# Loop order of three-pass fp32 products: the kind of pass outside, the k blocks inside

## The chip, the cores and the metric

The kernel runs on one NeuronCore of one Trainium2 chip. The metric is the device time of one execution in microseconds (us). TensorE does the matrix products, VectorE (DVE), ScalarE (ACT) and GpSimd (POOL) the elementwise work, and SyncE (SP) issues most of the transfers. A weight load (LDWEIGHTS) and the matmul that uses it are two rows of the trace, under PEld and PE.

## The reference, cut to what matters

One step of a single decoder layer on 1024 prompt tokens and 8 sampled tokens, all in float32:

```python
xn = rmsnorm(x, ln1_g)
u, v, q, k, va, ga, gb = split(xn @ w_in)          # 1024 x 5632
a = gelu(u) * (tril(sgu_w) @ rmsnorm(gelu(v)) + sgu_b)
b = sliding_window_attention(q, k, va)             # 16 heads, window 128
h = sigmoid(ga) * (a @ w_oa) + sigmoid(gb) * (b @ w_ob)
x = x + h @ w_out
x = x + square(relu(rmsnorm(x, ln2_g) @ w_up)) @ w_down
y = rmsnorm(x, lnf_g)
```

Each large product sums over 1024 rows of a weight matrix; a block of 128 of these rows is called k here.

## The kernel before, in words

Every large product is made of float32r numbers in three passes. An operand is split into a high part (rounded to float32r, by ScalarE at L771) and a low part (the rest, by VectorE), and a product is w_hi·x_hi + w_hi·x_lo + w_lo·x_hi. Each pass is one matmul for a k block, and all of them add into the same bank of PSUM.

**First stage, until about 362 us.** `bank()` (L1522 to L1535) fills one bank: 8 k blocks, three passes each, with 344 columns of tokens. It makes most of the projections q, k and v of the attention and g_b, with the weights `w_hi` and `w_lo` and the inputs `xn_hi` and `xn_lo`. `filler` and `gate_bank` call it, the latter at times with half of the k blocks (`ks`). All of its waits stand ahead of its first matmul. Between these banks stand the attention's short matmuls: scores (L1600), transposes (L1520) and values (L1618).

**Second stage, from about 362 us to the end.** The remaining 14 matrix products of 1032 x 1024 x 1024 are done by a scheme with seven half-size products each in place of eight (Strassen's, in Winograd's form), 98 in all. They are counted `n = 7 * g + i`: `g` is the matrix product (0 to 13), `i` the half-size one (0 to 6). `product(g, i, p)` does one of the four 128-row output blocks `p` of a half-size product: for both token halves `b` (258 columns each, one PSUM bank each) it runs over 4 k blocks (`MH`), with three passes each, 24 matmuls. A half-size product is thus 96 matmuls, and there are 9408 in the trace at L1788.

The inputs of half-size product n lie in `xp_hi[n % 2]` and `xp_lo[n % 2]`, two k blocks of which are written at a time: ScalarE writes a half of `xp_hi`, then VectorE the same half of `xp_lo` (L1278, 1.23 us), and this raises `xp_split`. TensorE waits for the first half at the first matmul of a product, and for the second half (`xp_split` at least 2n + 2) ahead of the first matmul on k = 2. Two more waits stand ahead of each block `p`: for the split weights (`wp_split`, at even `p`) and for the results of the product before having left the banks (`moved`). VectorE does its work in an order that is written out by hand: in each half of a product it moves results, splits the next weights, finishes outputs that are complete, and splits the next inputs.

Of the kernel before, what the change touches and what calls it, by code (L numbers as in the profile page):

```python
# [34 lines left out]
def build_trunk(nc, x_prompt, x_sample, cache_k, cache_v, ln1_g, w_in, sgu_norm_g, sgu_w, sgu_b,  # L35
# [58 lines left out]
    with ExitStack() as ctx:  # L94
# [9 lines left out]
        def place(name, shape, dt, offset):  # L104
            return nc.alloc_sbuf_tensor_at(name, shape, dt, offset=offset)
# [10 lines left out]
        xn_hi = place("xn_hi", [P, KT, T], F32R, r_0)  # L116
        xn_lo = place("xn_lo", [P, KT, T], F32R, r_0b)
# [49 lines left out]
        w_hi = place("w_hi", [P, 2, KT, P], F32R, r_whi)  # L167
        w_lo = place("w_lo", [P, 2, KT, P], F32R, r_wlo)
# [5 lines left out]
        MH = KT // 2  # L174
# [59 lines left out]
        def bank_of(n):  # L234

            return ps[:, n % NT if n != NT + 1 else 4, 0:TN]
# [12 lines left out]
        def sem(name):  # L249
            return ctx.enter_context(nc.semaphore(name))  # L250
# [45 lines left out]
        xp_hi_ready, xp_split = sem("xp_hi_ready"), sem("xp_split")  # L296
# [52 lines left out]
        def moved(g, i, p):  # L349

            sums = sum(e < g for e in adds_up)
            if g in adds_up:
                return out_v, 12 * (g - sums) + 28 * sums + 4 * i + p + 1
            if i in (0, 2, 3, 4):
                return out_a, 16 * (g - sums) + 4 * (0, 2, 3, 4).index(i) + p + 1
            return out_v, 12 * (g - sums) + 28 * sums + 4 * (1, 5, 6).index(i) + p + 1
# [1159 lines left out]
        def _(pe):  # L1516
# [5 lines left out]
            def bank(j, n, s, b, ready=None, ks=range(KT)):  # L1522

                if b == 0:
                    pe.wait_ge(w_split, j + 3)
                if ready is not None:
                    pe.wait_ge(xn_done, ready)
                if n is not None:
                    pe.wait_ge(bank_free, n + 1)
                for k in ks:  # L1530
                    for p, (w, x) in enumerate(((w_hi, xn_hi), (w_hi, xn_lo), (w_lo, xn_hi))):
                        last = mm(ps[:, b, 0:TN] if n is None else bank_of(n), w[:, s, k, :], x[:, k, b * TN:(b + 1) * TN],  # L1532
                                  start=(k == 0 and p == 0), stop=(k == KT - 1 and p == 2))
                if k == KT - 1:
                    last.then_inc(bank_done if b < NT - 1 else job_done, 1)  # L1535
# [26 lines left out]
            for t in range(NTOK):  # L1562
                r = ROWS[t]
                pe.wait_ge(x_in[t], 16)
                if t >= 2:
                    pe.wait_ge(xt_moved, t - 1)
                    pe.wait_ge(xt_moved_v, t - 1)
                for k in range(KT):
                    last = turn(turned(t)[:, k, 0:r], x_stage[0:r, t, k * P:(k + 1) * P], r)
                last.then_inc(xt_done, 1)  # L1570
                if t >= 2:
                    spread(t - 2)
                for e in {4: (0,), 5: (1, 2), 6: (3,), 7: (4,), 8: (5,)}.get(t, ()):
                    keys_values(e)
                if t >= 7:
                    bank(1, 3, 1, 0, ready=3, ks=range((t - 7) * KT // 2, (t - 6) * KT // 2))
            spread(NTOK - 2)
            pe.wait_ge(xt_moved, 8)
            pe.wait_ge(xt_moved_v, 8)
            keys_values(6)  # L1580
            bank(1, 4, 1, 1, ready=6, ks=range(KT // 2))
            spread(NTOK - 1)
            keys_values(7)
            keys_values(8)
            bank(1, 4, 1, 1, ks=range(KT // 2, KT))
            pe.wait_ge(xt_moved, NTOK)
            pe.wait_ge(xt_moved_v, NTOK)
# [45 lines left out]
            for u in range(NU):  # L1633
                g, b = u // NBLK, u % NBLK
# [35 lines left out]
            for n in range(NB // 2 + 1):  # L1670
# [8 lines left out]
                if n >= 1:  # L1679
                    pe.wait_ge(dk_moved, n)  # L1680
                    for m in range(4):
                        b = 2 * (n - 1) + m // 2
# [87 lines left out]
            def product(g, i, p):  # L1770

                n = 7 * g + i
                if p % 2 == 0:
                    pe.wait_ge(wp_split, 2 * n + p // 2 + 1)
                if n > 0:
                    pe.wait_ge(*(moved(g, i - 1, p) if i > 0 else moved(g - 1, 6, p)))
                if n == 0 and p == 2:
                    pe.wait_ge(wt_ready, 1)
                if n == 7 * G_U:
                    pe.wait_ge(*((vn_ready, NTOK) if p < 2 else (mix_ready, NTOK)))  # L1780
                passes = ((wp_hi, xp_hi), (wp_hi, xp_lo), (wp_lo, xp_hi))
                first = i in (0, 1, 5)
                for b in range(2):
                    for k in range(MH):
                        if p == 0 and b == 0 and k % 2 == 0:
                            pe.wait_ge(xp_split, 2 * n + k // 2 + 1)
                        for m, (w, x) in enumerate(passes):
                            last = mm(ps[:, 2 * p + b, 0:HN], w[:, (2 * n + p // 2) % 2, k, p % 2 * P:(p % 2 + 1) * P],  # L1788
                                      x[n % 2][:, k, b * HN:(b + 1) * HN], start=(first and k == 0 and m == 0),
                                      stop=(k == MH - 1 and m == 2), skip_group_check=not first)  # L1790
                last.then_inc(prod_done, 1)
# [12 lines left out]
            for n in range(7 * NM):  # L1804
                for p in range(4):
                    if n == 7 * NM - 1 and p == 3:
                        turn_y(0)
                        turn_y(1)
                    if n == 7 * G_UP + 1 and p == 3:
                        pe.wait_ge(var_ready, 1)  # L1810
                    product(n // 7, n % 7, p)
                    if n == 7 * G_V + 6 and p == 1:
                        sums_v(0)
                    if n == 7 * G_V + 6 and p == 2:
                        turn_v(0)
                    if n == 7 * G_V + 6 and p == 3:
                        turn_v(1)
                        for t in range(NTOK):
                            mix_v(t)
                            if t == 2:  # L1820
                                sums_v(1)
                            if t + 2 < NTOK:
                                turn_v(t + 2)
                    if n == 7 * G_UP + 1 and p == 1:
                        pe.wait_ge(*moved(G_UP, 0, 3))
                        sums(6).then_inc(ss_ready, 1)
# [32 lines left out]
```

## Time and profile before

| | |
|---|---|
| time, median of 3 runs | 1535.7 us (1535.64 to 1535.91) |
| span of the profiled execution | 1535.4 us, from its first to its last instruction |
| what lies around that span | 0.3 us, the median less the span |
| TensorE busy | 1519.2 us, 99% of the span |
| VectorE busy | 1074.5 us, 70% |
| ScalarE busy | 764.5 us, 50% |
| GpSimd busy | 192.5 us, 13% |
| matmuls and weight loads | 12186 of each |

The busy time of an engine is the time in which at least one of its instructions was under way. Matmuls overlap: one of 258 columns lasts 0.28 us from its start to its end, but the next begins 0.12 us after it. The distance from start to start is called the pitch below, and it is the pitch that adds up to the time.

### The profile page before, as it was taken

What the parts mean: (1) busy time and instruction counts of PE and PEld (TensorE: products, weight loads), DVE (VectorE), ACT (ScalarE), POOL (GpSimd) and SP (SyncE); (2) the same over time, 40 slices, a digit from 0 to 9 for tenths busy, and PEclk for the clock granted to TensorE, in tenths of its full rate; (3) what the DMA queues carried; (4) which work ended last, traced back from release to release, by engine and by line L of the source; (5) the groups of instructions that cost most, each with busy time, mean ns of one, the idle gap of its engine ahead of it and who ended that gap; (6) DMA issues with size and microseconds to landing.
All of it is one profiled execution on the core that took longest, in us unless ns stands there. A gap on an engine that the chain in (4) does not pass through costs nothing.

```text
span 1535.4 us, 28799 instructions
## 1 busy us (share of the span) xinstructions
PE 1519.2 (99%) x12186; PEld 1491.0 (97%) x12186; DVE 1074.5 (70%) x1445; ACT 764.5 (50%) x1153; POOL 192.5 (13%) x195
## 2 busy tenths in 40 slices
PE   8999999999999999999999999999999999999998
PEld 7988989999999999999999999999999999999997
DVE  7676565315686786857688777867697669776975
ACT  6565555425536645565434745335543454335533
POOL 7132232100000410000010300000000000000001
PEclk9999999999999999999999999999999999999999
DMA  9611011317695344545697376454544545454512
GB/s 252 204 58 30 29 31 30 97 42 199 196 302 153 100 111 111 148 121 145 152 234 200 103 149 168 111 155 95 163 111 143 133 138 138 131 135 115 157 28 111
DMA packets 109495, 200.65 MB, mean 131 GB/s; under 512 B 19696, under 2 KB 47344, under 8 KB 102040
## 3 DMA queue, kind: packets, MB, share of 16 engines
q1 hardware_dynamic: 92008, 128.74, 25.4%
q0 software_dynamic: 9840, 62.94, 21.3%
q10 hardware_dynamic: 7520, 7.14, 1.5%
q8 instruction: 96, 1.57, 0.4%
q14 instruction: 31, 0.25, 0.0%
HBM read 121.81 MB, written 19.30 MB: 92 GB/s over the span
## 4 chain that ended last, share of the span: by engine, by line
PE 96%; DVE 2%; issue 0%; DMA 0%; ACT 0%; POOL 0%; SPq 0%; DVEq 0%
PE ps L1788 73%; PE ps L1532 14%; PE ps L1520 3%; PE ps L1618 2%; PE ps L1600 2%; PE ps L1558 1%; PE ps L1766 1%; DVE y_t L1509 1%; DMA x_stage<-in_x_prompt 0%; DVE k_lo L1132 0%; POOL prob L630 0%; PE ps L1684 0%; PE ps L1706 0%; PE ps L1540 0%; DVE prob L1156 0%
## 5 line engine op out<-in xcount | busy, mean ns | idle before, releaser
L1788 PE MATMUL ps<-xp_lo,wp_hi 128*128 128x258 f32 x3136 | 888.9, 283 | 0.0
L1788 PE MATMUL ps<-xp_hi,wp_hi 128*128 128x258 f32 x3136 | 886.1, 283 | 0.8 <-ACT gate_b L771 0.5
L1788 PE MATMUL ps<-xp_hi,wp_lo 128*128 128x258 f32 x3136 | 882.8, 282 | 0.0
L1788 PEld LDWEIGHTS ps<-xp_hi,wp_hi 128*128 128x128 f32 x3136 | 593.9, 189 | 1.5 <-ACT gate_b L771 0.8
L1788 PEld LDWEIGHTS ps<-xp_hi,wp_lo 128*128 128x128 f32 x3136 | 593.6, 189 | 0.0
L1788 PEld LDWEIGHTS ps<-xp_lo,wp_hi 128*128 128x128 f32 x3136 | 591.7, 189 | 0.0
L771 ACT ACTIVATE wp_hi<-wbuf 128x1024 fp32r<-128x1024 f32 x196 | 208.0, 1061 | 530.1 <-PE ps L1788 529.9
L1272 DVE TENSOR_TENSOR wp_lo<-wbuf,wp_hi 128x1024 fp32r<-128x1024 f32 x196 | 244.3, 1246 | 155.0 <-ACT wp_hi L771 155.0
L1532 PE MATMUL ps<-xn_hi,w_hi 128*128 128x344 f32 x456 | 150.7, 331 | 0.0
L1532 PE MATMUL ps<-xn_hi,w_lo 128*128 128x344 f32 x456 | 145.6, 319 | 0.0
L1532 PE MATMUL ps<-xn_lo,w_hi 128*128 128x344 f32 x456 | 145.6, 319 | 0.0
L1294 DVE TENSOR_TENSOR res<-res,ps 128x516 f32<-128x516 f32 x140 | 95.2, 688 | 67.4 <-PE ps L1788 67.2
L1278 DVE TENSOR_TENSOR xp_lo<-t,xp_hi 128x1032 fp32r<-128x1032 f32 x82 | 100.9, 1231 | 31.8 <-ACT xp_hi L771 31.8
L1532 PEld LDWEIGHTS ps<-xn_hi,w_hi 128*128 128x128 f32 x456 | 85.7, 188 | 12.7 <-issue 12.1
L771 ACT ACTIVATE xp_hi<-t 128x1032 fp32r<-128x1032 f32 x82 | 87.0, 1061 | 1.8 <-DVE t L1372 1.8
L1532 PEld LDWEIGHTS ps<-xn_lo,w_hi 128*128 128x128 f32 x456 | 85.7, 188 | 0.0
L1532 PEld LDWEIGHTS ps<-xn_hi,w_lo 128*128 128x128 f32 x456 | 85.7, 188 | 0.0
L630 POOL TENSOR_TENSOR prob<-prob,rden 128x1024 f32<-128x1024 f32 (+1 forms) x32 | 57.3, 1789 | 171.9 <-DVE rden L1163 171.9
L844 ACT ACTIVATE prob<-prob,nmax 128x257 f32<-128x257 f32 (+1 forms) x128 | 62.0, 487 | 25.6 <-DVE nmax L1156 25.6
L1278 DVE TENSOR_TENSOR xp_lo<-r_f,xp_hi 128x1032 fp32r<-128x1032 f32 x48 | 58.9, 1226 | 0.0
L1084 DVE TENSOR_TENSOR w_lo<-raw,w_hi 128x1024 fp32r<-128x1024 f32 x19 | 35.2, 1853 | 33.0 <-ACT w_hi L771 32.9
L665 POOL DMA_DIRECT2D wbuf<-wbuf x14 | 12.5, 891 | 353.2 <-DMA wbuf<-in_w_down 127.7
(208 smaller groups left out, 1579.5 us busy)
## 6 DMA issues: line engine op xcount, KB each, us to landing
wbuf<-wbuf POOLq DMA_DIRECT2D x57, 1024.0 KB, 7.5
wbuf<-in_w_up SPq DMA_DIRECT2D x24, 1024.0 KB, 5.2
wbuf<-in_w_down SPq DMA_DIRECT2D x24, 1024.0 KB, 5.1
wbuf<-in_w_in SPq DMA_DIRECT2D x18, 1024.0 KB, 5.5
raw<-in_w_in SPq DMA_DIRECT2D x38, 256.0 KB, 3.3
wbuf<-in_w_ob SPq DMA_DIRECT2D x6, 1024.0 KB, 7.9
wbuf<-in_w_oa SPq DMA_DIRECT2D x6, 1024.0 KB, 4.9
wbuf<-in_w_out SPq DMA_DIRECT2D x6, 1024.0 KB, 6.9
```

The lines of the kernel that those rows point to most:

```text
L630: nc.gpsimd.tensor_tensor(p, p, rden[:, slot, :].unsqueeze(2).to_broadcast([P, HPG, 2 * P - lo]), ALU.mult).then_inc(probs_ready, 1)
L771: return nc.scalar.activation(dst, src, ACT.Copy)
L844: last = nc.scalar.activation(s_, s_, ACT.Exp, scale=-1.0, bias=nmax[:, slot, h:h + 1], accum_out=den[:, slot, h:h + 1])
L1084: tt(w_lo[:, s], raw[:, s], w_hi[:, s].bitcast(F32), ALU.subtract).then_inc(w_split, 1)
L1272: tt(wp_lo[:, h % 2], w_source(g, i, q), wp_hi[:, h % 2].bitcast(F32), ALU.subtract).then_inc(wp_split, 1)
L1278: tt(xp_lo[n % 2][:, two, :], x_source(n // 7, n % 7, half), xp_hi[n % 2][:, two, :].bitcast(F32), ALU.subtract).then_inc(xp_split, 1)
L1294: tt(slot, slot, banks(p), ALU.subtract if minus else ALU.add).then_inc(out_v, 1)
L1520: return nc.tensor.transpose(out, in_, ident[0:r, 0:r])
L1532: last = mm(ps[:, b, 0:TN] if n is None else bank_of(n), w[:, s, k, :], x[:, k, b * TN:(b + 1) * TN], start=(k == 0 and p == 0), stop=(k = ...
L1600: last = mm(ps[:, 3 + 2 * slot + h // 2, c + lo:c + 2 * P], q_st[par][:, h, b * P:(b + 1) * P], k_[:, keys], start=(n == 0), stop=(n == 1))
L1618: last = mm(ps[odd * HD:(odd + 1) * HD, 7, 0:2 * P], v_dup[par][:, b - 1 + kb, :], p_t[:, kb, :, :].rearrange("p (t r) q -> p r t q", r=2) ...
L1788: last = mm(ps[:, 2 * p + b, 0:HN], w[:, (2 * n + p // 2) % 2, k, p % 2 * P:(p % 2 + 1) * P], x[n % 2][:, k, b * HN:(b + 1) * HN], start=( ...
```

## The change

In `bank()` and in `product()` the loop over the three kinds of passes is put outside the loop over the k blocks. The matmuls, their operands, their bank and their number stay as they were; all hi·hi blocks of a bank come first, then all w_hi·x_lo, then all w_lo·x_hi. In `product()` the wait for the second half of the inputs keeps its place ahead of the first matmul on k = 2.

```diff
@@ bank()
-                for k in ks:
-                    for p, (w, x) in enumerate(((w_hi, xn_hi), (w_hi, xn_lo), (w_lo, xn_hi))):
+                for p, (w, x) in enumerate(((w_hi, xn_hi), (w_hi, xn_lo), (w_lo, xn_hi))):
+                    for k in ks:
                         last = mm(ps[:, b, 0:TN] if n is None else bank_of(n), w[:, s, k, :], x[:, k, b * TN:(b + 1) * TN],
                                   start=(k == 0 and p == 0), stop=(k == KT - 1 and p == 2))
@@ product()
                 for b in range(2):
-                    for k in range(MH):
-                        if p == 0 and b == 0 and k % 2 == 0:
-                            pe.wait_ge(xp_split, 2 * n + k // 2 + 1)
-                        for m, (w, x) in enumerate(passes):
+                    for m, (w, x) in enumerate(passes):
+                        for k in range(MH):
+                            if p == 0 and b == 0 and m == 0 and k % 2 == 0:
+                                pe.wait_ge(xp_split, 2 * n + k // 2 + 1)
                             last = mm(ps[:, 2 * p + b, 0:HN], w[:, (2 * n + p // 2) % 2, k, p % 2 * P:(p % 2 + 1) * P],
                                       x[n % 2][:, k, b * HN:(b + 1) * HN], start=(first and k == 0 and m == 0),
                                       stop=(k == MH - 1 and m == 2), skip_group_check=not first)
```

On TensorE, this is the start of half-size product n = 7 (g = 1, i = 0) before; the first three rows end the product ahead of it, and a wait stands in brackets at the instruction that it holds back:

```order
L1788 MATMUL ps<-xp_hi_135,wp_hi 128x258
L1788 MATMUL ps<-xp_lo_137,wp_hi 128x258
L1788 MATMUL ps<-xp_hi_135,wp_lo 128x258
L1788 MATMUL ps<-xp_hi_136,wp_hi 128x258 [waits xp_split,out_v,wp_split]
L1788 MATMUL ps<-xp_lo_138,wp_hi 128x258
L1788 MATMUL ps<-xp_hi_136,wp_lo 128x258
L1788 MATMUL ps<-xp_hi_136,wp_hi 128x258
L1788 MATMUL ps<-xp_lo_138,wp_hi 128x258
L1788 MATMUL ps<-xp_hi_136,wp_lo 128x258
L1788 MATMUL ps<-xp_hi_136,wp_hi 128x258 [waits xp_split]
```

The second wait for `xp_split` stands ahead of the seventh matmul of the product. And this is the same place after the change, where x4 stands for four matmuls in a row, on k = 0 to 3:

```order
L1788 MATMUL ps<-xp_hi_135,wp_lo 128x258 x4
L1788 MATMUL ps<-xp_hi_136,wp_hi 128x258 [waits xp_split,out_v,wp_split]
L1788 MATMUL ps<-xp_hi_136,wp_hi 128x258
L1788 MATMUL ps<-xp_hi_136,wp_hi 128x258 [waits xp_split]
L1788 MATMUL ps<-xp_hi_136,wp_hi 128x258
L1788 MATMUL ps<-xp_lo_138,wp_hi 128x258 x4
L1788 MATMUL ps<-xp_hi_136,wp_lo 128x258 x4
```

The same wait now holds back the third matmul: four matmuls that stood ahead of it stand behind it.

In the first stage the rows of TensorE for a half bank (`ks` of 4 blocks) read like this after the change, where before three single rows repeated four times; the waits are at the first matmul in both:

```order
L1532 MATMUL ps<-xn_hi,w_hi 128x344 [waits bank_free,xn_done,w_split]
L1532 MATMUL ps<-xn_hi,w_hi 128x344 x3
L1532 MATMUL ps<-xn_lo,w_hi 128x344 x4
L1532 MATMUL ps<-xn_hi,w_lo 128x344 x4
```

No wait moves here; only the order of the twelve matmuls does.

## Rows read from the trace of the kernel before

**Rows 1.** The page, busy time by engine: busy us, share of the span, instructions.

```profile
PE 1519.2 (99%) x12186; PEld 1491.0 (97%) x12186; DVE 1074.5 (70%) x1445; ACT 764.5 (50%) x1153; POOL 192.5 (13%) x195
```

**Rows 2.** The page, the chain that ended last: shares of the span by engine.

```profile
PE 96%; DVE 2%; issue 0%; DMA 0%; ACT 0%; POOL 0%; SPq 0%; DVEq 0%
```

**Rows 3.** Who TensorE waited for: us in total, times, longest us.

```profile
PE ps L1788 <- ACT gate_b L771: 0.5, 1, 0.5
...
PE ps L1788 <- DVE xp_lo L1278: 0.2, 1, 0.2
```

**Rows 4.** The page, groups: count, busy us, mean ns of one, idle before it.

```profile
L1788 PE MATMUL ps<-xp_lo,wp_hi 128*128 128x258 f32 x3136 | 888.9, 283 | 0.0
L1788 PE MATMUL ps<-xp_hi,wp_hi 128*128 128x258 f32 x3136 | 886.1, 283 | 0.8 <-ACT gate_b L771 0.5
L1788 PE MATMUL ps<-xp_hi,wp_lo 128*128 128x258 f32 x3136 | 882.8, 282 | 0.0
...
L1532 PE MATMUL ps<-xn_hi,w_hi 128*128 128x344 f32 x456 | 150.7, 331 | 0.0
```

**Rows 5.** The timeline, first matmuls of half-size products 51, 52 and 53: start, duration.

```profile
978.26 0.28 PE L1788 MATMUL ps<-xp_hi,wp_hi 128*128 128x258 f32 x1
...
989.75 0.28 PE L1788 MATMUL ps<-xp_hi,wp_hi 128*128 128x258 f32 x1
...
1001.26 0.28 PE L1788 MATMUL ps<-xp_hi,wp_hi 128*128 128x258 f32 x1
```

**Rows 6.** The timeline in a bank of the first stage: two matmuls 13 pitches apart.

```profile
100.45 0.32 PE L1532 MATMUL ps<-xn_lo,w_hi 128*128 128x344 f32 x1
...
102.49 0.32 PE L1532 MATMUL ps<-xn_hi,w_lo 128*128 128x344 f32 x1
```

**Rows 7.** The timeline, start of half-size product 7; idle before in brackets.

```profile
443.03 1.23 DVE L1278 TENSOR_TENSOR xp_lo<-xn,xp_hi 128x1032 fp32r<-128x1032 f32 x1
...
443.26 0.36 PE L1788 MATMUL ps<-xp_hi,wp_hi 128*128 128x258 f32 x1 [0.17 <-DVE xp_lo L1278]
...
443.93 0.28 PE L1788 MATMUL ps<-xp_hi,wp_lo 128*128 128x258 f32 x1
...
444.31 0.19 PEld L1788 LDWEIGHTS ps<-xp_hi,wp_hi 128*128 128x128 f32 x1 [0.31 <-DVE xp_lo L1278]
444.31 0.39 PE L1788 MATMUL ps<-xp_hi,wp_hi 128*128 128x258 f32 x1
...
444.53 0.29 PE L1788 MATMUL ps<-xp_lo,wp_hi 128*128 128x258 f32 x1
```

**Rows 8.** The timeline, second input half and third matmul, of products 49, 91 and 42.

```profile
954.23 1.23 DVE L1278 TENSOR_TENSOR xp_lo<-r_f,xp_hi 128x1032 fp32r<-128x1032 f32 x1
...
955.50 0.28 PE L1788 MATMUL ps<-xp_hi,wp_lo 128*128 128x258 f32 x1
...
1437.22 1.23 DVE L1278 TENSOR_TENSOR xp_lo<-r_f,xp_hi 128x1032 fp32r<-128x1032 f32 x1
...
1438.49 0.28 PE L1788 MATMUL ps<-xp_hi,wp_lo 128*128 128x258 f32 x1
...
867.93 3.46 DVE L1278 TENSOR_TENSOR xp_lo<-xf,xp_hi 128x1032 fp32r<-128x1032 f32 x1
...
871.48 0.28 PE L1788 MATMUL ps<-xp_hi,wp_lo 128*128 128x258 f32 x1
```

**Rows 9.** Windows behind the column sums (PE busy, granted clock, DMA), and the timeline there.

```profile
890.00:891.00 1.00, 1.00 (x9) 0.78 0.00 0
891.00:892.00 1.00, 1.00 (x7) 0.50 0.00 0
...
893.00:895.00 2.00, 2.00 (x16) 0.76 0.74 104
...
891.09 0.42 PE L1788 MATMUL ps<-xp_hi,wp_hi 128*128 128x258 f32 x1
...
891.73 0.42 PE L1788 MATMUL ps<-xp_hi,wp_hi 128*128 128x258 f32 x1
```

## The prediction

> **What bounds the kernel now.** I read the page's busy times first, then the chain that ended last, then the waits of TensorE, and at last the timeline at single matmuls. TensorE is busy for 1519.2 of 1535.4 us, and VectorE, the next, for 70% [rows 1]. The chain that ended last runs through TensorE for 96% [rows 2]. In the second stage TensorE hardly waits: of its two entries at L1788 one is 0.5 us at the stage's start and the other 0.2 us on VectorE's xp_lo [rows 3]. So the time is the number of matmuls times their pitch, plus what little TensorE stands. The change leaves the number alone; it can act on the pitch and on when TensorE must wait.
>
> **The pitch now.** The mean duration of a matmul (283 ns) is no price, since matmuls overlap. Half-size product 51 takes 989.75 - 978.26 = 11.49 us for its 96 matmuls and product 52 takes 11.51 us [rows 5]: 119.7 and 119.9 ns a matmul, 119.8 in the mean. 258 columns at 2.4 GHz are 107.5 ns, so 12.3 ns of each pitch are something else. In the first stage 13 pitches take 2.04 us [rows 6], 156.9 ns each, where 344 columns at 2.4 GHz are 143.3 ns: 13.6 ns over. These excesses are 9408 x 12.3 ns = 116 us and 1368 x 13.6 ns = 19 us in all, and an order that removed or raised them would be seen at once.
>
> **What the change does to the pitch: nothing, by my choice.** Before, the three kinds of neighbours are: hi·hi to w_hi·x_lo (same weights, other input tile), to w_lo·x_hi (both change), and to the next k block. If one of these kinds were dear, the group that it follows would stand out. The three groups of L1788 last 283, 283 and 282 ns in the mean over 3136 each [rows 4], though in one the following weights are the same tile and in the two others not. After the change nine of twelve neighbours stay in the same three tiles and step by one k block; I have no row of exactly that kind at 258 columns, so I bound it. The nearest rows are the two products: the same order with the inputs in another place of memory gives 11.49 or 11.51 us [rows 5], which is 0.2 ns a matmul. Taken both ways over 9408 + 1368 = 10776 matmuls this is 2.2 us less or 2.2 us more. I take 0 and keep both ends, as the difference can have either sign.
>
> Weights are loaded for each matmul, 12186 loads for 12186 matmuls [rows 1]: the pair that shares its weights today gets nothing for it, and breaking it up costs nothing. The Trainium skill, in "TensorE: Matmul & The Clock Gate", section "Step-by-step: what each phase is for", says that the separate load lets one load the weights once and multiply many times; by that the old order would save one load in three, and the new order lose it. The trace does not agree that anything is saved here, by the equal counts just named.
>
> **What it does to the waits.** The wait for the second half of the inputs moves from the seventh matmul of a product to the third, 4 x 0.12 = 0.48 us earlier. It is behind the first matmul, so the first half's wait, those for the weights and those for the banks stay where they were, and nothing on another engine moves by itself. Queued behind the waiting matmul is the rest of the product, and VectorE and ScalarE wait for its results.
>
> - *Product 7 (g = 1, i = 0)*, the one that waits today. xp_lo ends at 443.03 + 1.23 = 444.26, the sixth matmul starts at 443.93, and the seventh at 444.31 [rows 7]. After the change the third waits for the same moment, and 94 matmuls instead of 90 remain: 4 x 0.12 = **0.48 us** more. The cost of starting again is in both.
> - *Products in which the half is only just in time.* In product 49 xp_lo ends at 955.46 and the third matmul starts at 955.50; in product 91 at 1438.45 and 1438.49 [rows 8]. By the timeline the same stands at the start of products 35, 63 and 77, five in all with 0.04 us to spare. Product 42 has 871.39 and 871.48, 0.09 us [rows 8]. A matmul held back starts 0.05 us after the end of xp_lo, with its weight load at the same moment, and the pitch behind it is 0.22 us instead of 0.12 [rows 7]: a stop costs 0.10 us, even a tiny one, since the load can't run ahead. The five cost 0.01 + 0.10 = 0.11 us each, 0.55 us; product 42 between 0 and 0.1, I take 0.05. Together **0.6 us**; the lower bound is 0 (the semaphore is there before the load is wanted), the upper 6 x 0.15 = 0.9 us.
> - *All others* have their second half over 0.7 us ahead of the third matmul, more than the 0.48 us by which the wait moves. If VectorE were 0.7 us later everywhere, each of the 98 would pay.
>
> In `bank()` all waits are ahead of the first matmul, so no term comes from there.
>
> **The sum.** 1535.4 (span) + 0.48 + 0.6 = 1536.5 us; the profiled execution lies 0.3 us below the median of the runs, so 1536.8 us is the forecast. A difference under 0.2%, 3.1 us, can't be told from none by a measurement of this kernel; this is one. The own range of this case is 1535.7 + 0.5 - 2.2 = 1534.0 to 1535.7 + 0.5 + 0.9 + 2.2 = 1539.3.
>
> **Rivals.**
> - *The pitch rises (slower).* In the new order two passes in a row read neighbouring blocks of one tile, and each product is 24 runs of four. If that costs 0.5 ns of pitch, 10776 x 0.5 = 5.4 us come on top: 1542.2 us. It decides from about 0.2 ns up (1.1 + 2.2 = 3.3 us). For it: products 51 and 52 differ although only the place of the inputs does [rows 5], so a fraction of a ns does hang on addresses. Against: the three kinds of neighbours cost alike [rows 4]. 0.16.
> - *The pitch falls a little (faster).* The same mechanism with the other sign, 0.5 ns: 1536.8 - 5.4 = 1531.4 us. It must give more than 0.4 ns to pass the bound, since the waits cost first. 0.09.
> - *The excess is the price of changing tiles.* Then it goes at nine of twelve neighbours: 9408 x 12.3 ns x 0.75 = 87 us and, at seven of eight neighbours or fewer, some 16 us in the first stage: about 1434 us. For it: at half the clock the excess is gone. From 891.09 to 891.73 three matmuls start, 0.213 us each, and 258 columns at 1.2 GHz are 0.215 us, with a granted clock of 0.50 [rows 9]; so the full pitch is bound by something slower than the array. Against: that something is the same for three unlike kinds of neighbours. 0.03.
>
> The Trainium skill, in "TensorE: Matmul & The Clock Gate", section "Back-to-back issue gap", gives a pitch of the columns at 2.4 GHz plus 2.5 ns, 110.0 and 145.8 ns here; the trace has 119.8 and 156.9. If the new order reached the page's figures, the time would be 1536.8 - 9408 x 9.8 ns - 1368 x 11.1 ns = 1429 us, an estimate from that page, close to the last rival.
>
> - *The clock falls elsewhere.* Behind the short column sums the granted clock is half for a while: 0.78 in the mean from 890 to 891, 0.50 from 891 to 892, 0.76 from 893 to 895 [rows 9]; with 0.50 from 892 to 893 between them these are 0.44 + 1 + 1 + 0.96 = 3.4 us at half the clock. At pitch 0.213 instead of 0.12 they cost 3.4 x (1 - 0.12 / 0.213) = 1.5 us. Should the new order meet it or miss it differently, 1.5 us go or come; this changes no verdict and lies within the range.
>
> **How the numbers follow.** Forecast 0.72, slower pitch 0.16, slightly faster pitch 0.09, excess gone 0.03. Of the forecast's 0.72, 0.04 lie above 1538.8, the bound of "slower". So faster 0.12, same 0.68, slower 0.20. The range goes from 1532.0 to 1541.5 us: it holds the forecast's own range and about half of each small rival, and leaves out the large gain.
>
> **What would show it.** In the changed profile: half-size products in the steady part of 11.49 and 11.51 us, within 0.02; the three groups of L1788 at 282 to 284 ns; in product 7 a wait of about 0.8 us ahead of the third matmul, starting again near 444.3, and all later work 0.48 us late; at the starts of products 35, 49, 63, 77 and 91 a pitch of about 0.2 us behind the third matmul. Wrong would be a product that takes 11.45 or 11.55 us throughout: then the order of k and of the passes is itself a price, and the sum above misses it.

## The result and the profile after

The changed kernel takes 1538.9 us in the median (16 runs), and the kernel before, run on the same chips, 1535.8 us: a ratio of 1.0019, 95% interval 1.0012 to 1.0026. That is 3.1 us slower. By the ratio it is just inside the 0.2% (3.1 us) that the prediction called no change, and the interval reaches to both sides of this bound. Of the 16 executions of either kernel 4 lie some 1.5 us above the others, which is about what the stretch at half the clock in the next paragraph costs.

The spans hide half of it: 1537.0 us after, 1535.4 before. The profiled execution of before had 3.4 us at half the clock [rows 9], worth 1.5 us (without the column sums its half-size product 43 takes 13.10 us; in e1, which is the same code there, with the full clock, 11.60). The one of after has no such stretch. Here is its window over the same column sums (us, PE busy, granted clock, DMA):

```profile
884.00:900.00 16.00, 16.00 (x137) 1.00 0.63 80
```

So the spans to compare are 1537.0 and 1533.9, and 3.2 us is what has to be found in the trace.

TensorE's waits in the changed kernel (us, times, longest) now have three entries on xp_lo, the longest 1.0 us; before it was one of 0.2 us [rows 3]:

```profile
PE ps L1520 <- DMA x_stage<-in_x_prompt: 4.9, 2, 4.6
PE ps L1788 <- DVE xp_lo L1278: 1.7, 3, 1.0
```

On the page the matmuls of L1788 last 282 ns in each group, where [rows 4] have 283, 283 and 282; only their busy times shrank, since a group's matmuls now overlap one another and overlapped time is counted once:

```profile
L1788 PE MATMUL ps<-xp_hi,wp_hi 128*128 128x258 f32 x3136 | 503.7, 282 | 2.3 <-DVE xp_lo L1278 1.7
L1788 PE MATMUL ps<-xp_hi,wp_lo 128*128 128x258 f32 x3136 | 503.2, 282 | 0.0
L1788 PE MATMUL ps<-xp_lo,wp_hi 128*128 128x258 f32 x3136 | 502.2, 282 | 0.0
```

**The pitch.** The first matmuls of half-size products 51, 52 and 53 (start, duration), to set against [rows 5]:

```profile
979.81 0.29 PE L1788 MATMUL ps<-xp_hi,wp_hi 128*128 128x258 f32 x1
...
991.32 0.28 PE L1788 MATMUL ps<-xp_hi,wp_hi 128*128 128x258 f32 x1
...
1002.79 0.29 PE L1788 MATMUL ps<-xp_hi,wp_hi 128*128 128x258 f32 x1
```

Odd products take 11.51 us (11.49 before), even ones 11.47 us (11.51 before). Both moved, in opposite ways. To the nanosecond, from the starts of all products, a pair takes 11.515 + 11.472 = 22.987 us and took 11.490 + 11.510 = 23.000; over 49 pairs this is 0.6 us less.

In the first stage it went the other way. Here are pieces of the chain that ended last (start, us, what), first of the kernel after, then of the one before:

```profile
100.44 4.00 PE ps L1532 x24
...
107.27 4.02 PE ps L1532 x24
```

```profile
100.25 3.97 PE ps L1532 x24
...
107.06 3.97 PE ps L1532 x24
```

A bank of 24 matmuls takes 0.03 to 0.05 us more. All stretches of L1532 together are 1.63 us longer, 1.2 ns a matmul (within a bank the mean pitch is 158.6 ns after and 157.4 before); the scores between them are 0.18 us shorter. The stage's first matmul of this line starts at 27.4 us in both traces, and the second stage at 362.29 before and 363.73 after:

```profile
363.73 75.01 PE ps L1788 x624
```

**The stops.** Product 7 in the changed kernel (start, duration, idle before in brackets). The third matmul waits 0.58 us for xp_lo and starts 0.05 us behind its end, as the seventh did in [rows 7]:

```profile
443.29 2.37 DVE L1278 TENSOR_TENSOR xp_lo<-xn,xp_hi 128x1032 fp32r<-128x1032 f32 x2
...
444.66 0.48 PE L1788 MATMUL ps<-xp_hi,wp_hi 128*128 128x258 f32 x2 [0.20 <-DVE xp_lo L1278]
...
445.71 0.30 PEld L1788 LDWEIGHTS ps<-xp_hi,wp_hi 128*128 128x128 f32 x2 [0.78 <-DVE xp_lo L1278]
445.71 0.51 PE L1788 MATMUL ps<-xp_hi,wp_hi 128*128 128x258 f32 x2 [0.58 <-DVE xp_lo L1278]
```

The product takes 0.50 us more than before (12.435 and 11.935 us), of which 0.025 is its pitch: 0.48 us for the wait. Products 35, 49, 63, 77 and 91 take 11.648 to 11.655 us where other odd ones take 11.515: 0.13 to 0.14 us each, 0.68 in all. Here is product 49, its third matmul (with its weight load) and its fourth:

```profile
955.68 1.23 DVE L1278 TENSOR_TENSOR xp_lo<-r_f,xp_hi 128x1032 fp32r<-128x1032 f32 x1
...
956.96 0.39 PE L1788 MATMUL ps<-xp_hi,wp_hi 128*128 128x258 f32 x1
956.96 0.30 PEld L1788 LDWEIGHTS ps<-xp_hi,wp_hi 128*128 128x128 f32 x2
...
957.18 0.28 PE L1788 MATMUL ps<-xp_hi,wp_hi 128*128 128x258 f32 x1
```

The third matmul starts 0.05 us behind the end of xp_lo together with its load, and the fourth 0.22 us later. And product 42 takes 12.678 instead of 11.472 us: 1.2 us. Its third matmul stands for 0.95 us:

```profile
874.40 0.51 PE L1788 MATMUL ps<-xp_hi,wp_hi 128*128 128x258 f32 x2 [0.95 <-DVE xp_lo L1278]
```

What it waits for is this (VectorE, then GpSimd):

```profile
868.59 3.49 DVE L1272 TENSOR_TENSOR wp_lo<-wbuf,wp_hi 128x1024 fp32r<-128x1024 f32 x1 [0.40 <-ACT wp_hi L771]
872.01 2.34 DVE L1278 TENSOR_TENSOR xp_lo<-xf,xp_hi 128x1032 fp32r<-128x1032 f32 x1
...
868.58 2.42 POOL L687 TENSOR_TENSOR sq_acc<-sq_acc,h_t 128x1032 f32<-128x1032 f32 x1
...
871.08 2.18 POOL L753 TENSOR_TENSOR sq_acc<-sq_acc 128x516 f32<-128x516 f32 x1
```

The same two operations before:

```profile
866.79 3.50 POOL L687 TENSOR_TENSOR sq_acc<-sq_acc,h_t 128x1032 f32<-128x1032 f32 x1
...
866.79 1.23 DVE L1272 TENSOR_TENSOR wp_lo<-wbuf,wp_hi 128x1024 fp32r<-128x1024 f32 x1 [0.40 <-ACT wp_hi L771]
```

In each kernel the two start within 0.02 us of each other. Before, VectorE's takes its usual 1.23 us and GpSimd's is drawn out from 2.4 to 3.50; after, GpSimd's takes 2.42 and VectorE's is drawn out to 3.49. The finer times of the trace have VectorE 6 ns ahead before, and GpSimd 17 ns ahead after. From here VectorE is 1.1 us late, and xp_lo is what comes late from it.

The parts add up (us): first stage 1.63 - 0.18 = 1.45, product 7 0.48, five stops 0.68, product 42 1.21, pitch of the second stage -0.64, together 3.2 us.

### The profile page after: what moved, and what is told of

The parts are those of the page before. It is cut to its first block, busy times and chain, and to the rows that moved or that the text cites. A ratio compares the mean times of both kernels' runs of the same rounds, so it can differ in the third digit from the quotient of the medians.

```text
span 1537.0 us, 28799 instructions
## 1 busy us (share of the span) xinstructions
PE 1518.7 (99%) x12186; PEld 1490.0 (97%) x12186; DVE 1076.5 (70%) x1445; ACT 763.9 (50%) x1153; POOL 191.2 (12%) x195
## 4 chain that ended last, share of the span: by engine, by line
PE 96%; DVE 2%; issue 1%; POOL 1%; ACT 0%; DMA 0%; DVEq 0%; POOLq 0%
PE ps L1788 73%; PE ps L1532 14%; PE ps L1520 3%; PE ps L1618 2%; PE ps L1600 2%; PE ps L1558 1%; PE ps L1766 1%; DVE y_t L1509 1%; DVE xp_lo L1278 0%; DVE k_lo L1132 0%; POOL prob L630 0%; POOL xg L609 0%; DMA x_stage<-in_x_prompt 0%; PE ps L1684 0%; PE ps L1706 0%
## 5 line engine op out<-in xcount | busy, mean ns | idle before, releaser
L1788 PE MATMUL ps<-xp_hi,wp_hi 128*128 128x258 f32 x3136 | 503.7, 282 | 2.3 <-DVE xp_lo L1278 1.7
L1788 PE MATMUL ps<-xp_hi,wp_lo 128*128 128x258 f32 x3136 | 503.2, 282 | 0.0
L1788 PE MATMUL ps<-xp_lo,wp_hi 128*128 128x258 f32 x3136 | 502.2, 282 | 0.0
L1788 PEld LDWEIGHTS ps<-xp_hi,wp_hi 128*128 128x128 f32 x3136 | 427.1, 188 | 3.6 <-DVE xp_lo L1278 1.9
L1788 PEld LDWEIGHTS ps<-xp_lo,wp_hi 128*128 128x128 f32 x3136 | 429.5, 189 | 0.0
L1788 PEld LDWEIGHTS ps<-xp_hi,wp_lo 128*128 128x128 f32 x3136 | 429.3, 189 | 0.0
L1532 PE MATMUL ps<-xn_hi,w_hi 128*128 128x344 f32 x456 | 87.4, 331 | 0.0
L1532 PEld LDWEIGHTS ps<-xn_hi,w_hi 128*128 128x128 f32 x456 | 71.5, 188 | 12.7 <-issue 12.1
L1532 PE MATMUL ps<-xn_hi,w_lo 128*128 128x344 f32 x456 | 82.8, 321 | 0.0
L1532 PE MATMUL ps<-xn_lo,w_hi 128*128 128x344 f32 x456 | 82.8, 321 | 0.0
L1532 PEld LDWEIGHTS ps<-xn_hi,w_lo 128*128 128x128 f32 x456 | 74.4, 188 | 0.0
L1532 PEld LDWEIGHTS ps<-xn_lo,w_hi 128*128 128x128 f32 x456 | 74.2, 188 | 0.0
```

## The experiments

Theory A is this list of parts. Theory B, the rival, is that the loss is the moved wait alone and that no pitch changed. The times of e1 to e6 and of e11 are medians of 11 runs, against 1535.8 us for the kernel before, run beside them.

**e1: the new order in the first stage alone.**

```diff
 bank():
-                for k in ks:
-                    for p, (w, x) in enumerate(...):
+                for p, (w, x) in enumerate(...):
+                    for k in ks:
```

> Only bank() has the new order; the second stage is as before. Theory A (the loss has parts: the pitch of the first stage 1.4 us, a moved wait 0.45 us, five short stops 0.7 us, a port collision at product 42 1.2 us, the pitch of the second stage -0.6 us): 1535.7 + 1.4 = 1537.1 us, the first stage 1.4 us longer, half-size products of 11.49 and 11.51 us as before. Theory B (all of it is the wait that moved, and no pitch changed): 1535.7 us, the first stage as before.

Measured 1536.9 us, ratio 1.0010 (1.0001 to 1.0019). The lines of the first stage come out as in the changed kernel, 1.63 us longer at L1532 and 0.18 us shorter in the scores; the even half-size products take 11.510 and the odd ones 11.490 us, as before. No wait moved in this edit, so B is out for this half.

**e2: the new order in the second stage alone.**

```diff
 product():
-                    for k in range(MH):
-                        ...
-                        for m, (w, x) in enumerate(passes):
+                    for m, (w, x) in enumerate(passes):
+                        for k in range(MH):
+                            ...
```

> Only product() has the new order; the first stage is as before. Theory A: 1535.7 + 0.45 + 0.7 + 1.2 - 0.6 = 1537.4 us, or 1536.2 us if VectorE gets the port first at product 42 (this hangs on some 20 ns of timing). Half-size products of 11.47 and 11.515 us. Theory B: 1538.8 us, all of the loss.

Measured 1537.4 us, ratio 1.0011 (1.0002 to 1.0020), with products of 11.472 and 11.515 us, five stops of 0.13 to 0.14 us, 12.665 us for product 42 and 12.435 for product 7. What e1 and e2 lose against before, 1.15 and 1.65 us, makes 2.8 of the 3.1 us.

**e3 and e4: the new order, but the wait back at the seventh matmul.** In both the first bank of each half-size product keeps the old order; e4 has the old `bank()` as well.

```diff
+                    outer = p == 0 and b == 0
+                    for k, m in ([(k, m) for k in range(MH) for m in range(3)] if outer else
+                                 [(k, m) for m in range(3) for k in range(MH)]):
+                        w, x = passes[m]
+                        if outer and m == 0 and k % 2 == 0:
+                            pe.wait_ge(xp_split, 2 * n + k // 2 + 1)
```

> The changed kernel, but the first bank of each half-size product (p = 0, b = 0) keeps the k blocks outside, so that the wait for the second input half stands ahead of the seventh matmul again. Theory A: the changed kernel less 0.45 and less 0.7, so 1538.8 - 1.15 = 1537.6 us with the collision still there but 0.5 us of it hidden (1537.1), and 1536.5 us without it; 1534.9 + 1.6 = 1536.5 is the sum of the two pitches. Theory B: 1535.7 us.

> The kernel before, with the new order in product() except in the first bank of each half-size product; bank() as before. Theory A: only the second stage's pitch is left, 0.6 us less, 1535.1 us if the port at product 42 goes to VectorE first, 1535.7 if not. Theory B: 1535.7 us in any case.

Measured 1538.0 us for e3, ratio 1.0015 (1.0005 to 1.0024), and 1536.6 us for e4, ratio 1.0006 (0.9997 to 1.0015), which alone can't be told from none: neither what A nor what B said. The five stops are gone in both (11.528 us, as nearly all odd products), so that part holds. But my sum took the pitch of the changed kernel over, and it isn't the same. Products 51, 52 and 53 of e4:

```profile
977.43 0.29 PE L1790 MATMUL ps<-xp_hi,wp_hi 128*128 128x258 f32 x1
...
988.96 0.28 PE L1790 MATMUL ps<-xp_hi,wp_hi 128*128 128x258 f32 x1
...
1000.44 0.29 PE L1790 MATMUL ps<-xp_hi,wp_hi 128*128 128x258 f32 x1
```

That is 11.53 and 11.48 us, 23.006 a pair, slower than either pure order: the pitch belongs to a sequence as a whole, not to its pieces. And the collision at product 42 is there in both, GpSimd 18 ns ahead; with the wait at the seventh matmul it still costs 0.73 us. For e4: 0.73 + 49 x 0.006 = 1.0 us, against 0.8 measured; for e3, with 1.45 from the first stage, 2.5 against 2.2.

**e5: the old order, and only the wait moved to the third matmul.**

```diff
-                        if p == 0 and b == 0 and k % 2 == 0:
-                            pe.wait_ge(xp_split, 2 * n + k // 2 + 1)
+                        if p == 0 and b == 0 and k == 0:
+                            pe.wait_ge(xp_split, 2 * n + 1)
                         for m, (w, x) in enumerate(passes):
+                            if p == 0 and b == 0 and k == 0 and m == 2:
+                                pe.wait_ge(xp_split, 2 * n + 2)
```

> The kernel before in both orders, but the wait for the second input half stands ahead of the third matmul of a half-size product, where the changed kernel has it. If the wait's place alone makes the stops: half-size products of 11.49 and 11.51 us as before, 0.45 us more at product 7 and 0.1 to 0.15 us more at products 35, 49, 63, 77 and 91, so 1535.8 + 0.45 + 0.7 = 1536.9 us; with a collision at product 42 up to 1538.1. If the stops come from the order of the matmuls itself: 1535.8 us.

Measured 1537.0 us, ratio 1.0007 (0.9998 to 1.0016), which alone can't be told from none, but the trace shows each part: product 7 takes 12.407 us (0.47 more), the five products 11.594 to 11.608 where others take 11.490 (0.10 to 0.12 more), product 42 11.570 (0.06 more; there wp_lo took 1.23 us and GpSimd's operation was drawn out, though the recorded starts are 1 ns apart). Together 1.1 us, and 1.2 between the medians. The stops come from the wait's place, not from the order.

**e6: the changed kernel, with GpSimd held back at product 42.**

```diff
                     for m in (1, 2, 3):
+                        if m == 2:
+                            pool.wait_ge(xp_split, 2 * 7 * G_UP + 2)
                         add_square(m)
```

> The changed kernel, and GpSimd waits ahead of its third sum of squares (m = 2) until VectorE has split the inputs of half-size product 42. If the 1.2 us at product 42 come from GpSimd and VectorE wanting to read at once, with GpSimd first: VectorE's wp_lo takes 1.2 instead of 3.5 us, product 42 takes 11.5 us instead of 12.7, and the time is 1538.9 - 1.2 = 1537.7 us. If they come from the order of the matmuls: 1538.9 us.

Measured 1537.4 us, 1.5 us less than the changed kernel's 1538.9, where 1.2 were expected (the trace has 1.2 at product 42; what the other 0.3 us are is not shown); ratio to before 1.0009 (1.0000 to 1.0018). VectorE's two operations have their usual lengths again, and GpSimd's comes after them:

```profile
868.43 1.22 DVE L1274 TENSOR_TENSOR wp_lo<-wbuf,wp_hi 128x1024 fp32r<-128x1024 f32 x1 [0.40 <-ACT wp_hi L773]
869.57 1.23 DVE L1280 TENSOR_TENSOR xp_lo<-xf,xp_hi 128x1032 fp32r<-128x1032 f32 x1
...
870.88 2.40 POOL L687 TENSOR_TENSOR sq_acc<-sq_acc,h_t 128x1032 f32<-128x1032 f32 x1 [7.37 <-DVE xp_lo L1280]
```

Product 42 takes 11.471 us. The 1.2 us were the collision. It isn't gone but has moved: GpSimd's next operations now meet the following pair of VectorE, from 874.18 us on, where wp_lo takes 2.74 and xp_lo 2.33 us, and TensorE does not wait for these (product 43 takes 13.51 us, column sums included, here and in the changed kernel). The Trainium skill, "SBUF — State Buffer", section "Who interferes with whom", has the mechanism: a VectorE operation with two inputs in SBUF contends with a GpSimd one that reads SBUF, the pair of ports that they share is an exclusive lock, and the order of issue decides who blocks. The traces agree: of the operations above, the one that comes second is longer by 1.1 to 2.3 us.

Who comes first can be read in eleven of the traces, in which the two operations start within 0.08 us of each other. In the changed kernel, e2, e3, e4 and e8 GpSimd's recorded start is 13 to 61 ns ahead and VectorE's wp_lo is drawn out to 3.4 or 3.5 us. In the kernel before, e1, e5, e7, e9 and e10 it is at most 4 ns ahead, or behind, and GpSimd's sum is drawn out instead.

**e7 to e10: what the pitch hangs on.** Four edits of the kernel before, one execution each. None of them computes the layer: e7 leaves out two columns of each token half, and the others read blocks that are not the right ones.

```diff
e7   columns of x and of the bank: HN (258) -> 256
e8   x[n % 2][:, k, b * HN:(b + 1) * HN] -> x[n % 2][:, 0, 0:HN]
e9   x's columns start at b * HN + n % 2 * (8 - 16 * b)
e10  w[:, (2 * n + p // 2) % 2, k, p % 2 * P:(p % 2 + 1) * P] -> w[:, (2 * n + p // 2) % 2, 0, 0:P]
```

> The kernel before with 256 instead of 258 columns in each matmul of the second stage: two columns of each token half are left out. If the pitch is the columns at 2.4 GHz and a fixed excess of 12.3 ns: 119.0 ns, products of 11.42 us. If the excess grows with the columns (the two widths of the kernel give 0.43 ns a column): 118.9 ns. If it comes from rows that end inside a 64-byte piece: clearly under 117 ns.

> The kernel before, but all matmuls of a half-size product read the block k = 0, b = 0 of x_hi or x_lo, so that the sums are not the reference's. If the pitch hangs on the address of the moving operand, all twelve starts of a bank repeat evenly and the product's time moves by 0.1% or more from 11.49 and 11.51; if it hangs on the weights' addresses, it stays.

> The kernel before, but in products of odd n the matmuls read their 258 columns 8 columns further on (b = 0) or back (b = 1), 32 bytes, so that the results are not the reference's. If the pitch hangs on the moving operand's address within 64 bytes: odd products take 11.51 us, as the even ones do, whose tile lies 32 bytes off in those 64. If it does not: 11.49 as before.

> The kernel before, but all matmuls of the second stage load the same block of w_hi or w_lo (slot 0, k = 0, first 128 columns), so that the products are not the reference's. If the pitch hangs on the weights' addresses, products take other times than 11.49 and 11.51 us; if on the moving operand alone, they stay at them.

First matmuls of products 51, 52 and 53 of e10, where the one weight block is in fact one in each of the two slots (the slot's index stayed in the edit, though the expectation says slot 0):

```profile
976.41 0.28 PE L1788 MATMUL ps<-xp_hi,wp_hi 128*128 128x258 f32 x1
...
987.90 0.28 PE L1788 MATMUL ps<-xp_hi,wp_hi 128*128 128x258 f32 x1
...
999.41 0.28 PE L1788 MATMUL ps<-xp_hi,wp_hi 128*128 128x258 f32 x1
```

11.49 and 11.51 us, as before to the nanosecond: where the weights lie within a slot does not matter. The same of e8:

```profile
983.16 0.28 PE L1788 MATMUL ps<-xp_hi,wp_hi 128*128 128x258 f32 x1
...
994.79 0.29 PE L1788 MATMUL ps<-xp_hi,wp_hi 128*128 128x258 f32 x1
...
1006.31 0.28 PE L1788 MATMUL ps<-xp_hi,wp_hi 128*128 128x258 f32 x1
```

11.63 and 11.52 us: with one input address in place of eight, odd products are 1.2% slower and even ones 0.1%. And of e7, with 256 columns:

```profile
971.70 0.28 PE L1788 MATMUL ps<-xp_hi,wp_hi 128*128 128x256 f32 x1
...
983.05 0.28 PE L1788 MATMUL ps<-xp_hi,wp_hi 128*128 128x256 f32 x1
...
994.49 0.28 PE L1788 MATMUL ps<-xp_hi,wp_hi 128*128 128x256 f32 x1
```

11.35 and 11.44 us, 118.2 and 119.2 ns a matmul. A plain price per column would give 119.0 in both, so the excess over 106.7 ns (256 columns at 2.4 GHz) is 11.5 or 12.5 ns by the tile read; it did not go away. e9, whose odd products read at the even ones' place within 64 bytes, has 11.513 us for the odd ones (11.510 was said) but 11.527 for the even ones, which were not touched. So the input address moves the pitch, and what came ahead in the stream does too. Which property of the address it is stays open. The whole kernels took 1525.5 us (e7), 1545.5 (e8), 1537.3 (e9) and 1535.3 (e10), beside 1535.4 for the kernel before with e7, e8 and e10, and 1535.8 with e9. The pitch is about 7 of e8's 10 us; its trace also has the collision (product 42 takes 12.31 us) and a product 43 that is 1.6 us slower, with a granted clock of 0.50 from 896 to 897 us.

**e11: the new order where it pays.** Even products gained by it, odd ones lost, and all stops but that of product 42 lie at odd n. So the new order goes into even products alone, with e6's wait.

```diff
+                    for k, m in ([(k, m) for m in range(3) for k in range(MH)] if n % 2 == 0 else
+                                 [(k, m) for k in range(MH) for m in range(3)]):
```

> The new order in the half-size products of even n alone (bank() and odd n as before), and GpSimd's wait of the kernel named e6. The addresses decide the pitch: even products 11.47 us as in the changed kernel, odd ones 11.49 as before, 49 x 0.038 = 1.9 us less; all six short stops lie at odd n and keep the seventh matmul. 1535.8 - 1.9 = 1533.9 us. If a product's pitch hangs on the product ahead of it as well: anything between 1533.9 and 1536.

Measured 1533.3 us, ratio 0.9982 (0.9973 to 0.9991): faster than both kernels, though by less than the 0.2% that the prediction called no change. Its products 51, 52 and 53:

```profile
975.81 0.29 PE L1791 MATMUL ps<-xp_hi,wp_hi 128*128 128x258 f32 x1
...
987.31 0.28 PE L1791 MATMUL ps<-xp_hi,wp_hi 128*128 128x258 f32 x1
...
998.77 0.29 PE L1791 MATMUL ps<-xp_hi,wp_hi 128*128 128x258 f32 x1
```

A pair takes 11.493 + 11.461 = 22.954 us, 0.046 less than before, 2.3 us over 49 pairs, and 2.5 us were measured. The even products are faster by another 0.011 us than in the changed kernel, with the same order inside: what differs is the products ahead of them and behind.

## Why the prediction was right, and where it was not

The time lies in the range and the effect, 0.19%, inside the bound of "same", but the forecast of 1536.8 us was 2.1 us short, and parts of it came out by other ways than I said. The forecast effect was 1.1 us and the measured one 3.1. What is missing is 1.2 us at product 42, 0.8 us of pitch and 0.1 us at the five stops. That the effect stayed within the bound is luck in part: the loss of pitch in the first stage was half made good by a gain in the second, and neither was forecast.

- **The base.** I took 1535.4 us as the span behind the 1535.7 us of the median, 0.3 us apart. That span had 1.5 us of half clock in it, which I had seen and priced, and the usual distance is 1.7 us (1538.75 and 1537.0 us in the profiled run of after). The difference of the two kernels does not hang on it, since the sum only adds to 1535.7.
- **Product 7** was given 0.48 us and cost 0.48 (0.47 in e5).
- **The five stops** were given 0.11 us each, and cost 0.10 to 0.12 in e5 and 0.13 to 0.14 in the changed kernel, where xp_lo ends 0.03 us later behind the start of these products (0.22 instead of 0.19 us).
- **Product 42** was given 0.05 us and cost 1.21. The step that failed is "nothing on another engine moves by itself". The 3.46 us of xp_lo there [rows 8], where 1.23 is usual, was the mark of a contended port, and I read it only as a time of arrival. In e5, where the order stayed, it cost 0.06 us, close to what I had said.
- **The pitch** was given 0, with 2.2 us either way. It is +1.45 us in the first stage with its scores and -0.64 us in the second, +0.8 in all, inside that bound. But the reason "three unlike kinds of neighbours cost alike" did not carry. It rests on mean durations, which I had myself called no price. They are 282 or 283 ns in both kernels, though the pitch has moved, and whole nanoseconds can't show tenths. The pitch is moved by the addresses of the input stream and by what precedes. The bound of 0.2 ns a matmul, from products 51 and 52, was too narrow for the first stage, which had 1.2 ns. In the second it was passed both ways, +0.26 ns in odd products and -0.40 in even ones, and held in the mean alone, -0.07 ns.
- **No gain for shared weights**: e10 shows the weights' place within a slot to be without effect, as the step supposed. That the reloads themselves cost nothing was not tried. The formula that I took from the section "Back-to-back issue gap" of the Trainium skill's page "TensorE: Matmul & The Clock Gate" stands there for an isolated matmul, and the section gives other figures for a stream of loads and matmuls; so the 1429 us were no forecast of that page for this stream, and no run came near them.
- The rival with the excess gone is out: no full product of 258 columns in any run is below 11.46 us. The rival of the slower pitch was right in kind for the first stage, with 1.2 ns a matmul where it had supposed 0.5, but over 1368 matmuls only. That of the clock was right in kind for the two profiled executions, of which only the one of before has the stretch at half the clock.
- **The signs.** Even products moved by 0.038 us, more than the 0.02 that I allowed, and so told against an unmoved pitch; my mark of being wrong, 11.45 or 11.55 us, was set too far out. Product 7's third matmul stood for 0.58 us (its weight load for 0.78), where about 0.8 was said, and went on at 445.71, not near 444.3, since the first stage had become 1.4 us longer. The pitch of 0.2 us behind the third matmul of product 49 is there.

## What to carry to other kernels

Even where TensorE has hardly a gap, exchanging two loops over the same matmuls moved the time here by one or two tenths of a percent, by the order in which the inputs are read and by where waits then stood. The sign differed from one input buffer to the other, so it pays to time each buffer's order by itself and to mix them. Where a VectorE or GpSimd operation in a trace is two or three times its usual length, look for one of the other engine that overlaps it: here an edit after which the starts had shifted against each other by some 20 ns turned who waits, and a wait that set the order took the cost away. And before building on a span, see whether it contains a stretch at half the clock.

## What was not expected of the hardware

- The pitch repeats to a nanosecond or so from product to product (11.510 and 11.490 us before, 11.472 and 11.515 after, on other chips too), though weights, data and traffic differ; the same input addresses in another order change it by -0.4% to +0.3%, and one address for all by +1.2% in odd products.
- At half the clock the excess is gone (0.213 us for 258 columns [rows 9]), and at full clock it is 12 ns.
- A few nanoseconds seem to decide which of two engines waits: with GpSimd's recorded start 4 ns ahead (e9) GpSimd was the one drawn out, with 13 ns (e2) VectorE, and 1.2 us of the kernel's time hung on it.
